# Differential attention heads mixed by the ratio of their sums, and weight splits issued later around them

## The chip, the core and the metric

The kernel runs on one core of a Trainium2 chip. TensorE multiplies 128x128 weights with streams of up to 512 columns into PSUM, VectorE and ScalarE do the element-wise work, GpSimd does some small products, SyncE issues most of the transfers. The metric is the time of one execution in device microseconds, median of several runs.

## The reference

Two transformer blocks on 256 tokens of width 1024, all in fp32. The first block (a feed-forward, sparse and stick-breaking attention, a feed-forward) is left as it is. In the second block the change touches the differential attention:

```python
def diff_attention(hn, w_qkv, w_o, lq1, lk1, lq2, lk2, subln_g, lambda_init, cos, sin):
    ...                                    # 8 heads, each with two queries and two keys of 64, a value of 128
    s = jnp.einsum('bqhcd,bkhcd->bhcqk', q_blk, k).astype(jnp.float32) * scale
    s = jnp.where(causal_mask(i, S)[None, None, None], s, -jnp.inf)
    p = jax.nn.softmax(s, axis=-1)
    a = p[:, :, 0] - lam * p[:, :, 1]
    ...                                    # o = a @ v
    o = rms_norm(o, subln_g, SUBLN_EPS) * (1.0 - lambda_init)
    return o.reshape(B, S, DIFF_V_WIDTH) @ w_o
```

The result is added to the residual h, and a squared-ReLU feed-forward follows. rms_norm divides by the root of the mean square plus an epsilon (1e-5 here), so a factor on a whole row drops out of it if the epsilon is scaled by the factor's square.

## The kernel before

Every weight matrix comes as a stream of units of 128x1024, two to a chunk of 1 MB. SyncE loads chunks into five slots (`raw`). A *split* step turns one unit into two parts that TensorE can multiply at its fp32r rate: ScalarE copies it rounded (`whi`), VectorE subtracts that from the unit (`wlo`). There are five places for split units, so unit w can only be split when unit w - 5 has been used. `feed` (L244) emits the splits that are possible at this point of the program, and with every second one the next load. While the list `hold` is not empty it emits none. Activations are kept as a high and a low part too (`n2hi`, `n2lo`), and a product takes three matmuls.

The program is a list of steps in one order, written out by Python; each engine runs its instructions of that list in order, and waits on semaphores for the others. Side work is put in between by a small planner (`Side`): `nudge` (L168) advances its clock and emits the next parts that are due, one part being the Python code between two `yield`s of a head.

In the differential stage a loop (L1210 to L1220) goes over the 8 heads and, in each, over the query and the key projection. A projection is a block of 24 matmuls with a nudge in its middle; then the *rope* step copies the result (ScalarE) and multiplies it by the cosine (GpSimd); then feed, then a nudge. The rope's end (a rotation on TensorE, a product and a sum on VectorE) comes with the next nudge. A head (`diff_head`, L1161) has four parts: masks, scores, maxima (VectorE), exponentials with their sums (ScalarE) and `diff_mix` (L2348, VectorE), which divides both exponentials by their sums and subtracts; the transposition of the mixed weights and its copy (ScalarE); the product with v, the squares (ScalarE), the variance (`rstd`), its root (GpSimd) and the scaling (`diff_scaled`, VectorE); the transposition of the result into a chunk of n2 (*part*: `n2hi` on ScalarE, `n2lo` on VectorE). In the loop, head h begins with the nudge behind key projection h+1; its second part comes behind key projection h+2, its third and fourth behind query projections h+3 and h+4. Heads 6 and 7 begin in the output stage.

The output stage is `rows_times` (L327) over the 8 units of `o_a`: unit n multiplies chunk n of n2, in four row steps (two halves of tokens i, two halves of columns f; three matmuls of 512 columns each). Its last three units (`LAST = 3`) are done by `last_units` (L300), with its own order of row steps; it asks for each chunk when it reaches it. From unit 5 on `hold` keeps the splits back. When the last unit has finished a bank (i, f), `x_add` (VectorE) adds it to h. `finish` (L617) then transposes h (`w_turn`), splits it into n1 (*part* again) and feeds the splits for the next stage, the feed-forward `mlp0`.

Of the kernel before, what the change touches and what calls it, by code (L numbers as in the profile page):

```python
# [8 lines left out]
P = 128  # L9
# [21 lines left out]
ALU = mybir.AluOpType  # L31
# [23 lines left out]
LAST = 3  # L55
# [138 lines left out]
def schedule():  # L194
# [16 lines left out]
    def stat(n=1):  # L211
        stats[0] += n
        assert stats[0] <= 400
        return stats[0] - n
# [82 lines left out]
        add("wide", b=b.at, free=b.free if ks[0] == 0 else [], w=w, ks=list(ks), ready=[parts.t[k] for k in ks],  # L297
            start=ks[0] == 0, stop=ks[-1] == 7, done="used" if ks[-1] == 7 else None)

    def last_units(names, meeting, cross, between=None):  # L300
        units, meets, done = [], [], [[None, None], [None, None]]
        order = [(n, 0, f) for n in range(LAST) for f in range(2)] + [(n, 1, f) for f in range(2) for n in range(LAST)]
        if not cross.halves:
            order = [(0, 0, 0), (0, 0, 1), (1, 0, 0), (1, 0, 1), (0, 1, 0), (2, 0, 0), (2, 0, 1), (1, 1, 0), (2, 1, 0),
                     (0, 1, 1), (1, 1, 1), (2, 1, 1)]
        for n, i, f in order:
            if n == len(units):
                if n and between is not None:
                    between()
                units.append(unit(names[n]))  # L310
                meets.append(meeting(n))
            act, ready = meets[n]
            ends = "used" if (i, f) == (1, 1) else "acc" if n == LAST - 1 else None
            add("row", i=i, f=f, w=units[n], act=act, ready=ready, free=[], start=False, stop=n == LAST - 1, done=ends)
            if ends == "used":
                t = release(units[n])
            elif ends:
                t = tick("acc")
            if n == LAST - 1:
                done[i][f] = t  # L320
                if not cross.halves:
                    cross.part(i, f, t)
                elif (i, f) == (0, 1):
                    cross.first(done[0])
        cross.second(done[1])

    def rows_times(names, chunks, parts, beside=None, cross=None, between=None, lead=None):  # L327

        def pair(k):
            while k not in parts.t:  # L330
                side.step()
            return (parts.name, k), parts.t[k]

        done, start = [[None, None], [None, None]], 0

        def unit_half(n, w, i, act, ready):
            last = n == len(names) - 1
            for f in range(2):
                ends = "used" if (i, f) == (1, 1) else "acc" if last else None
                add("row", i=i, f=f, w=w, act=act, ready=ready, free=fix[2 * i].free + fix[2 * i + 1].free if n == 0 else [],  # L340
                    start=n == 0, stop=last, done=ends)
                if ends == "used":
                    t = release(w)
                elif ends:
                    t = tick("acc")
                if last:
                    done[i][f] = t

        if lead is not None:
            units, start = [], 3  # L350
            for i in range(2):
                for n in range(start):
                    if i == 0:
                        units.append(unit(names[n]))
                    k, w = chunks[n], units[n]
                    hi, lo = parts.half[k, i]
                    late_x = n == 0
                    add("passes", i=i, w=w, act=(parts.name, k), hi=hi, lo=lo, late_x=late_x, start=n == 0,
                        free=[fix[2 * i + f].free for f in range(2)] if n == 0 else [[], []], done="used" if i else None)
                    if i:  # L360
                        release(w)
                        feed()
                    elif n == 1:
                        lead()
            if beside:
                beside()
        for n in range(start, len(names)):
            if cross is not None and n == len(names) - LAST:
                hold.append(n)
                return last_units(names[n:], lambda m: pair(chunks[n + m]), cross, between)  # L370
            act, ready = pair(chunks[n])
            w = unit(names[n])
            for i in range(2):
                unit_half(n, w, i, act, ready)
                if between is not None:
                    between()
            if beside:
                beside()
            feed()
        return done  # L380
# [527 lines left out]
    side = Side(5)  # L908
# [252 lines left out]
    def diff_head(hh):  # L1161
        parts, held = [], [banks.take(), banks.take()]
        add("diff_masks", banks=[b.at for b in held], free=[b.free for b in held])
        for c, b in enumerate(held):
            tk = tick("dfl")
            add("diff", hh=hh, c=c, b=b.at, q=t_q[hh], k=t_q[8 + hh], full=tk)
            ex = rooms.take()
            sm, t_e = softmax("bank", b.at, ex.at, ex.free, tk)
            banks.give(b, t_e)
            parts.append((ex, sm, t_e))  # L1170
        (x0, s0, t0), (x1, s1, t1) = parts
        r0, r1 = stat(2), stat(2)
        add("diff_mix", x0=x0.at, x1=x1.at, s0=s0, s1=s1, r0=r0, r1=r1, t0=t0, t1=t1, nl=lam_at, nl_t=t_nl, base=counts["dfm"])
        t = tick("dfm", 7)
        rooms.give(x1, t)
        yield 4
        pt, t = transpose_p(x0, [t])
        yield
        b, tk = times_v(pt, "vd", P, P * hh, [t, *t_vd])
        ov, ds, ssq = rooms.take(), rooms.take(), stat(2)  # L1180
        t = tick("dsq", 2)
        add("diff_square", b=b.at, full=tk, rooms=(ov.at, ds.at), free=[ov.free, ds.free], ssq=ssq)
        r, t_r = rstd(ssq, 2, P, 1e-5, t)
        add("diff_scaled", b=b.at, r=r, r_t=t_r, room=ov.at, free=ov.free)
        t_ov = tick("dov", 2)
        banks.give(b, t_ov)
        rooms.give(ds, t)
        yield 4
        b = banks.take()
        tk = tick("dot")  # L1190
        add("diff_turn", b=b.at, free=b.free, room=ov.at, after=t_ov)
        rooms.give(ov, tk)
        chunk_parts(n2, hh, b, tk, ("mod", 32), t_g8)
# [16 lines left out]
    for hh in range(8):  # L1210
        for g in (0, 8):
            if hh == 7:
                banks.retire(fix[2:4] if g else fix[0:2])
            b = banks.take()
            tk = block(b, 0, unit(("qk", g + hh)), n1, side.nudge)
            rope = roped(("kT", hh) if g else ("qT", hh), not g, b, tk, 1.0 if g else 0.125, by_r)
            next(rope)
            feed()
            side.nudge()
            side.soon(rope_end(g + hh, rope))  # L1220
    while banks.leaving:
        side.step(False)
    cross = Whole([(n1, ("cl", COLS["mlp_g"]), None, list)])
    rows_times([("o_a", k) for k in range(8)], range(8), n2, None, cross, between_halves)
    cross.finish()

    def norms_later(cross):
# [175 lines left out]

    "va", "vb", "wi", "kdup", "ki", "qka", "qkd", "relu", "score", "best", "sel", "max", "exp", "rcp", "ptc",
    "spb", "outa", "sta", "std", "stz", "ste", "outb", "tabd", "rpx", "rpy", "rps", "rpd", "lam", "lexp", "vd", "vda",
    "dfm", "dsq", "dov", "kn", "vm", "vma", "qna", "qnd", "lts",
)


# [676 lines left out]
def vector_program(nc, q, S, m, steps):  # L2086
# [9 lines left out]
    for st in steps:  # L2096
# [12 lines left out]
        elif kind == "rstd":  # L2109
            q.wait_ge(*st.after)  # L2110
            v, sums = m.stat(st.v, st.width), m.stat(st.ssq, st.width)
            if st.eps_t:
                q.wait_ge(*st.eps_t)
                e.scalar_tensor_tensor(v, sums, 1.0 / st.n, m.stat(st.eps), ALU.mult, ALU.add).then_inc(S["xv"], 1)
            else:
                e.tensor_scalar(v, sums, 1.0 / st.n, st.eps, ALU.mult, ALU.add).then_inc(S["xv"], 1)
        elif kind in ("root", "inverse"):
# [229 lines left out]
            times(m.vd[:, st.i, 0:512], m.bank(2 * st.i), m.stat(st.r)).then_inc(S["vd"], 1)  # L2347
        elif kind == "diff_mix":  # L2348
            x0, x1, n0 = m.wk[:, st.x0, :], m.wk[:, st.x1, :], st.base
            r0, r1 = m.stat(st.r0, 2), m.stat(st.r1, 2)  # L2350
            q.wait_ge(*st.t0)
            e.reciprocal(r0, m.stat(st.s0, 2)).then_inc(S["dfm"], 1)
            q.wait_ge(*st.t1)
            e.reciprocal(r1, m.stat(st.s1, 2)).then_inc(S["dfm"], 1)
            q.wait_ge("dfm", n0 + 2)
            q.wait_ge(*st.nl_t)
            times(r1, r1, m.stat(st.nl)).then_inc(S["dfm"], 1)
            for i in range(2):
                a, n = keys(i)
                times(x0[:, a:a + n], x0[:, a:a + n], m.stat(st.r0 + i)).then_inc(S["dfm"], 1)  # L2360
                q.wait_ge("dfm", n0 + 4 + 2 * i)
                e.scalar_tensor_tensor(x0[:, a:a + n], x1[:, a:a + n], m.stat(st.r1 + i), x0[:, a:a + n], ALU.mult,
                                       ALU.add).then_inc(S["dfm"], 1)
        elif kind == "diff_scaled":
# [210 lines left out]
```

## Time and profile before

| | |
|---|---|
| timed runs (us) | 1170.21, 1170.32, 1172.19; median 1170.32 |
| profiled execution | 1172.11 us, span 1170.8 us |
| TensorE matmul busy | 1133.5 us, 97% of the span |
| VectorE busy | 833.1 us, 71% |
| ScalarE busy | 629.2 us, 54% |
| GpSimd busy | 50.9 us, 4% |
| DMA | 231.12 MB, mean 197 GB/s |
| chain that ended last | TensorE 65%, VectorE 17%, ScalarE 8% |

The profile is one execution. Busy time is a sum over the whole span, so the share says what is worth little; what counts is which engine waits in a stage, and for whom. The times in the rows further down are microseconds from the span's start, and an idle time in brackets names the instruction whose end released the waiting one.

### The profile page before, as it was taken

How to read it: one execution, taken by the hardware profiler on the slowest of the kernel's cores; microseconds unless marked ns; L12 is line 12 of the kernel's file. 1: busy time of each engine (PE TensorE's matmuls, PEld its weight loads, DVE VectorE, ACT ScalarE, POOL GpSimd, SP SyncE). 2: the span in 40 equal slices, each digit the busy share in tenths (PEclk: the TensorE clock that was granted, in tenths of full speed). 3: DMA queues.
4: the chain of work that ended last, by engine and by line, in shares of the span. 5: the costliest groups of instructions: out<-in, count | busy, mean ns of one | idle time of the engine just before them, and what ended most of it. 6: DMA issues, size and time to landing. Idle time of an engine off the chain costs nothing.

```text
span 1170.8 us, 16873 instructions
## 1 busy us (share of the span) xinstructions
PE 1133.5 (97%) x6590; PEld 989.4 (85%) x6590; DVE 833.1 (71%) x1423; ACT 629.2 (54%) x1169; POOL 50.9 (4%) x69
## 2 busy tenths in 40 slices
PE   8999999989999999999999889999999989999997
PEld 7989898789987788888899778888888978888886
DVE  6888688877666766666778867666667766766665
ACT  6664254646656655555745445555446554654453
POOL 2200000000000000000011100000000100000000
PEclk9999999999999999999999999999999999999999
DMA  9989999673322566668362234555553524555530
GB/s 386 421 311 343 327 354 257 245 311 109 109 96 85 201 220 210 237 216 211 132 215 97 85 109 170 195 195 195 180 184 140 181 72 153 198 206 181 183 141 36
DMA packets 36993, 231.12 MB, mean 197 GB/s; under 512 B 6825, under 2 KB 8241, under 8 KB 9522
## 3 DMA queue, kind: packets, MB, share of 16 engines
q1 hardware_dynamic: 31536, 225.59, 55.4%
q10 hardware_dynamic: 5378, 4.45, 1.2%
q8 instruction: 53, 0.87, 0.3%
q14 instruction: 26, 0.21, 0.1%
HBM read 228.95 MB, written 1.07 MB: 196 GB/s over the span
## 4 chain that ended last, share of the span: by engine, by line
PE 65%; DVE 17%; ACT 8%; issue 4%; DMA 3%; POOL 2%; ACTq 0%; POOLq 0%; DVEq 0%
PE pacc L1576 33%; PE ps L1576 32%; DVE wlo L2094 7%; DVE raw L2107 3%; ACT whi L1849 3%; DMA gate_rows<-mod 2%; ACT wk L2032 1%; POOL st L2400 1%; DMA raw<-in_stream 1%; DVE st L2294 1%; ACT arena L1948 1%; ACT wk L1964 1%; DMA cl<-in_cols 1%; DVE h L2203 1%; DVE arena L2330 1%
## 5 line engine op out<-in xcount | busy, mean ns | idle before, releaser
L2094 DVE TENSOR_TENSOR wlo<-raw,whi 128x1024 fp32r<-128x1024 f32 x353 | 423.1, 1223 | 125.1 <-ACT whi L1849 124.8
L1576 PE MATMUL ps<-both,whi 128*128 128x256 f32 (+1 forms) x1712 | 458.4, 340 | 2.7 <-ACT wk L2032 1.3
L1849 ACT ACTIVATE whi<-raw 128x1024 fp32r<-128x1024 f32 x353 | 366.7, 1057 | 112.1 <-PE pacc L1576 40.2
L1576 PE MATMUL ps<-both,wlo 128*128 128x256 f32 x1256 | 352.4, 281 | 0.0
L1576 PEld LDWEIGHTS ps<-both,whi 128*128 128x128 f32 x1712 | 295.1, 190 | 43.3 <-issue 3.9
L1576 PEld LDWEIGHTS ps<-both,wlo 128*128 128x128 f32 x1256 | 237.9, 190 | 2.9
L1576 PE MATMUL pacc<-whi,both 128*128 128x512 f32 (+1 forms) x320 | 96.1, 386 | 4.3 <-DVE both L2212 2.8
L2107 DVE SCALAR_TENSOR_TENSOR raw<-raw,silu_c 128x1024 f32<-128x1024 f32 x72 | 89.8, 1255 | 4.4 <-DMA raw<-in_stream 4.4
L1576 PE MATMUL pacc<-whi,mhi 128*128 128x512 f32 x228 | 90.7, 398 | 0.0
L1849 ACT ACTIVATE sg<-ps 128x256 f32<-128x256 f32 x98 | 37.3, 381 | 98.8 <-PE ps L1576 95.3
L1576 PE MATMUL pacc<-whi,mlo 128*128 128x512 f32 x228 | 89.4, 392 | 0.0
L1576 PE MATMUL pacc<-wlo,mhi 128*128 128x512 f32 x228 | 89.1, 391 | 0.0
L1576 PE MATMUL pacc<-both,whi 128*128 128x256 f32 x384 | 76.1, 294 | 0.2 <-POOL both L2414 0.2
L1576 PEld LDWEIGHTS pacc<-whi,both 128*128 128x128 f32 x320 | 58.5, 188 | 18.2 <-DVE both L2212 4.4
L1576 PE MATMUL pacc<-whi,hhi 128*128 128x512 f32 x172 | 68.0, 395 | 0.0
L1576 PE MATMUL pacc<-whi,hlo 128*128 128x512 f32 x172 | 67.4, 392 | 0.0
L1576 PE MATMUL pacc<-wlo,hhi 128*128 128x512 f32 x172 | 67.2, 391 | 0.0
L2400 POOL TENSOR_TENSOR st<-st,mod 128x1 f32<-128x1 f32 (+1 forms) x35 | 20.3, 582 | 1005.0 <-DVE st L2119 814.3
L1576 PEld LDWEIGHTS pacc<-both,whi 128*128 128x128 f32 x384 | 61.3, 192 | 1.3 <-POOL both L2414 0.4
L2150 DVE TENSOR_TENSOR hm<-ps,sg 128x256 f32<-128x256 f32 x64 | 27.1, 423 | 44.9 <-ACT sg L1849 44.7
L1576 PE MATMUL pacc<-wlo,both 128*128 128x512 f32 (+1 forms) x160 | 58.1, 381 | 0.1
L1849 ACT ACTIVATE mhi<-hm 128x256 fp32r<-128x256 f32 x52 | 21.7, 418 | 60.2 <-DVE hm L2152 40.6
(283 smaller groups left out, 1532.4 us busy)
## 6 DMA issues: line engine op xcount, KB each, us to landing
raw<-in_stream SPq DMA_DIRECT2D x213, 1024.0 KB, 5.1
gates<-gate_rows ACTq DMA_DIRECT2D x3, 512.0 KB, 6.3
h<-in_x SPq DMA_DIRECT2D x2, 512.0 KB, 4.2
cst<-in_const ACTq DMA_DIRECT2D x1, 1024.0 KB, 4.9
arena<-bias_rows ACTq DMA_DIRECT2D x1, 1024.0 KB, 19.6
arena<-in_final_g SPq DMA_DIRECT2D x1, 512.0 KB, 6.0
out<-tmp SPq DMA_DIRECT2D x2, 256.0 KB, 2.1
out<-tmp ACTq DMA_DIRECT2D x2, 256.0 KB, 2.5
```

Of the source, the lines that this page charges most:

```text
L1576: return e.matmul(o, a, b, start=start, stop=stop)
L1849: return e.activation(o, a, ACT.Copy, **how)
L1948: e.activation(m.arena[:, 6144 + 512 * st.n:6656 + 512 * st.n], m.h[:, st.i, half(st.f)], ACT.Square, scale=D ** -0.5, accum_out=m.stat(st ...
L1964: t = e.activation(z, o, ACT.Identity, bias=m.factors(st.shift, k), scale=m.factors(st.scale, k))
L2032: e.activation(m.wk[:, st.dst, a:a + n], src[:, a:a + n], ACT.Exp, bias=m.stat(st.mx + i), accum_out=m.stat(st.sm + i)).then_inc(S["exp"], 1)
L2094: return e.tensor_tensor(o, a, hi.bitcast(F32), ALU.subtract)
L2107: e.scalar_tensor_tensor(src, src, 1.0, m.silu_c[:, :], ALU.mult, ALU.mult, accum_out=m.adac[:, k:k + 1]).then_inc(S["ada"], 1)
L2150: e.tensor_tensor(u, m.bank(st.b)[:, 0:T], m.sg[:, st.m, :], ALU.add).then_inc(S["sums"], 1)
L2203: e.scalar_tensor_tensor(o, a, m.stat(st.r), o, ALU.mult, ALU.add).then_inc(S["xnew"], 1)
L2294: e.tensor_reduce(m.stat(st.mx + i), src[:, a:a + n], AX_X, ALU.max, negate=True).then_inc(S["max"], 1)
L2330: e.tensor_tensor(to[r, 2 * n + c, :], x[r, :], y[r, :], ALU.add).then_inc(S["rpd"], 1)
L2400: e.tensor_tensor(m.stat(r, width), m.stat(v, width), ex, ALU.pow).then_inc(S["xr"], 1)
```

## The change

Four things are done. `diff_mix` no longer divides both parts by their sums: it leaves the first one as it is and adds the second one times (-lambda) x (sum of the first / sum of the second); the row is then larger by the first sum, so the epsilon of the following normalization is multiplied by the sum's square. In the projection loop the nudge comes ahead of the feed. In the output stage (`late`) the splits are held from unit 3 on, and three are emitted behind the last head's chunk. And the last three units run in turn, four row steps each.

```diff
+        if late:
+            order = [(n, i, f) for n in range(LAST) for i in range(2) for f in range(2)]
...
+        def last_pair(m):
+            meets = pair(chunks[n + m])
+            if late and m == LAST - 1:
+                hold.clear()
+                feed(limit=3)
+                hold.append(n)
+            return meets
+
         for n in range(start, len(names)):
+            if late and n == LAST:
+                hold.append(n)
             if cross is not None and n == len(names) - LAST:
                 hold.append(n)
-                return last_units(names[n:], lambda m: pair(chunks[n + m]), cross, between)
+                return last_units(names[n:], last_pair, cross, between, late)
...
             next(rope)
+            side.nudge()
             feed()
-            side.nudge()
             side.soon(rope_end(g + hh, rope))
...
-    rows_times([("o_a", k) for k in range(8)], range(8), n2, None, cross, between_halves)
+    rows_times([("o_a", k) for k in range(8)], range(8), n2, None, cross, between_halves, late=True)
...
-        r, t_r = rstd(ssq, 2, P, 1e-5, t)
+        r, t_r = rstd(ssq, 2, P, eps, t, t_eps)
...
         elif kind == "diff_mix":
             x0, x1, n0 = m.wk[:, st.x0, :], m.wk[:, st.x1, :], st.base
-            r0, r1 = m.stat(st.r0, 2), m.stat(st.r1, 2)
-            q.wait_ge(*st.t0)
-            e.reciprocal(r0, m.stat(st.s0, 2)).then_inc(S["dfm"], 1)
+            r1, s0 = m.stat(st.r1, 2), m.stat(st.s0, 2)
             q.wait_ge(*st.t1)
             e.reciprocal(r1, m.stat(st.s1, 2)).then_inc(S["dfm"], 1)
+            q.wait_ge(*st.t0)
+            e.scalar_tensor_tensor(m.stat(st.eps, 2), s0, 1e-5, s0, ALU.mult, ALU.mult).then_inc(S["dfe"], 1)
+            q.wait_ge("dfm", n0 + 1)
+            q.wait_ge(*st.nl_t)
+            e.scalar_tensor_tensor(r1, r1, m.stat(st.nl), s0, ALU.mult, ALU.mult).then_inc(S["dfm"], 1)
             q.wait_ge("dfm", n0 + 2)
-            q.wait_ge(*st.nl_t)
-            times(r1, r1, m.stat(st.nl)).then_inc(S["dfm"], 1)
             for i in range(2):
                 a, n = keys(i)
-                times(x0[:, a:a + n], x0[:, a:a + n], m.stat(st.r0 + i)).then_inc(S["dfm"], 1)
-                q.wait_ge("dfm", n0 + 4 + 2 * i)
                 e.scalar_tensor_tensor(x0[:, a:a + n], x1[:, a:a + n], m.stat(st.r1 + i), x0[:, a:a + n], ALU.mult,
                                        ALU.add).then_inc(S["dfm"], 1)
```

## Rows read from the trace of the kernel before

**Rows 1.** Timeline of TensorE: start, us, what [idle before, releaser].
```profile
646.18 1.55 PE L1576 MATMUL ps<-arena 128*128 128x128 f32 x8
...
654.16 0.70 PE L1576 MATMUL pacc<-sg,cst 128*128 128x256 f32 x2 [0.83 <-ACT sg L1849]
...
664.11 0.47 PE L1576 MATMUL ps<-both,whi 128*128 128x256 f32 x2 [1.27 <-ACT wk L2032]
...
670.97 0.50 PE L1576 MATMUL pacc<-whi,n2hi 128*128 128x512 f32 x1 [1.18 <-DVE wk L2091]
...
694.17 0.48 PE L1576 MATMUL pacc<-whi,n2hi 128*128 128x512 f32 x1 [2.33 <-DVE n2lo L2178]
...
699.14 0.47 PE L1576 MATMUL pacc<-whi,n2hi 128*128 128x512 f32 x1 [1.18 <-DVE n2lo L2178]
```

**Rows 2.** Timeline of VectorE over one head, from one scaling to the next.
```profile
648.44 0.61 DVE L2091 TENSOR_SCALAR wk<-pacc,st 128x128 f32<-128x128 f32 x2 [0.80 <-POOL st L2400]
...
650.32 1.23 DVE L2094 TENSOR_TENSOR wlo<-raw,whi 128x1024 fp32r<-128x1024 f32 x1
651.46 1.15 DVE L2294 TENSOR_REDUCE st<-ps 128x1 f32<-128x128 f32 x4
...
653.86 0.17 DVE L2354 RECIPROCAL st<-st 128x2 f32<-128x2 f32 x1 [0.64 <-ACT wk L2032]
...
654.20 0.80 DVE L2091 TENSOR_SCALAR wk<-wk,st 128x128 f32<-128x128 f32 x1
655.03 0.35 DVE L2362 SCALAR_TENSOR_TENSOR wk<-wk,st 128x128 f32<-128x128 f32 x1
655.30 0.35 DVE L2091 TENSOR_SCALAR wk<-wk,st 128x256 f32<-128x256 f32 x1
655.68 0.48 DVE L2362 SCALAR_TENSOR_TENSOR wk<-wk,st 128x256 f32<-128x256 f32 x1
...
659.38 0.61 DVE L2091 TENSOR_SCALAR wk<-pacc,st 128x128 f32<-128x128 f32 x2 [0.81 <-POOL st L2400]
```

**Rows 3.** Timeline of ScalarE behind the exponentials: the rope copy, the split's copy.
```profile
653.71 0.39 ACT L1849 ACTIVATE sg<-pacc 128x256 f32<-128x256 f32 x1
653.98 1.07 ACT L1849 ACTIVATE whi<-raw 128x1024 fp32r<-128x1024 f32 x1
```

**Rows 4.** Timeline of GpSimd: the rope's cosine product.
```profile
654.18 0.73 POOL L2422 TENSOR_TENSOR hm<-sg,arena 128x256 f32<-128x256 f32 x1 [5.08 <-ACT sg L1849]
```

**Rows 5.** DMA issues, 600 to 706 us: count, KB, median us to landing.
```profile
raw<-in_stream SPq DMA_DIRECT2D x10, 1024.0 KB, 4.9
```

**Rows 6.** Timeline of VectorE in the output stage: split, low half of chunk 6, last addition.
```profile
692.41 1.22 DVE L2094 TENSOR_TENSOR wlo<-raw,whi 128x1024 fp32r<-128x1024 f32 x1
693.55 0.48 DVE L2178 SCALAR_TENSOR_TENSOR n2lo<-ps,mod,n2hi 128x256 fp32r<-128x256 f32 x1
...
704.31 0.69 DVE L2197 TENSOR_TENSOR h<-h,pacc 128x512 f32<-128x512 f32 x1 [1.41 <-PE pacc L1576]
```

**Rows 7.** Timeline of TensorE at the stage's end: h is turned, the next stage begins.
```profile
704.11 0.60 PE L1714 MATMUL ps<-cst,h 128*128 128x128 f32 x4
...
704.88 0.60 PE L1714 MATMUL ps<-cst,h 128*128 128x128 f32 x4
...
706.32 0.47 PE L1576 MATMUL ps<-both,whi 128*128 128x512 f32 x1 [0.30 <-DVE both L2178]
```

**Rows 8.** Timeline of ScalarE: the high half of chunk 7.
```profile
698.00 0.47 ACT L1849 ACTIVATE n2hi<-ps,mod 128x256 fp32r<-128x256 f32 x1 [5.65 <-PE ps L1818]
```

**Rows 9.** Busy time by stretch: length, TensorE busy, granted clock, DMA; middle row: all engines.
```profile
251.45:254.80 3.35, 3.35 (x15) 0.50 0.71 220
...
659.00:670.00 11.00, 9.52 (x69) 8.58 (x67) 8.80 (x22) 5.53 (x18) 2.19 (x4) 1.00 0.26 95
...
695.00:698.75 3.75, 2.96 (x9) 0.54 0.00 0
```

**Rows 10.** Timeline of TensorE ahead of the first of these stretches.
```profile
248.71 0.30 PE L1745 MATMUL ps<-cst,tmp 128*128 128x128 f32 x1 [1.97 <-DVE tmp L2248]
```

More of the change, by code:

```diff
@@ L298, in wide_block, with last_units @@
             start=ks[0] == 0, stop=ks[-1] == 7, done="used" if ks[-1] == 7 else None)
-    def last_units(names, meeting, cross, between=None):
+    def last_units(names, meeting, cross, between=None, late=False):
         units, meets, done = [], [], [[None, None], [None, None]]
@@ L325, in last_units, with rows_times @@
         cross.second(done[1])
-    def rows_times(names, chunks, parts, beside=None, cross=None, between=None, lead=None):
+    def rows_times(names, chunks, parts, beside=None, cross=None, between=None, lead=None, late=False):
         def pair(k):
@@ L1171, in diff_head @@
         (x0, s0, t0), (x1, s1, t1) = parts
-        r0, r1 = stat(2), stat(2)
-        add("diff_mix", x0=x0.at, x1=x1.at, s0=s0, s1=s1, r0=r0, r1=r1, t0=t0, t1=t1, nl=lam_at, nl_t=t_nl, base=counts["dfm"])
-        t = tick("dfm", 7)
+        r1, eps = stat(2), stat(2)
+        add("diff_mix", x0=x0.at, x1=x1.at, s0=s0, s1=s1, r1=r1, eps=eps, t0=t0, t1=t1, nl=lam_at, nl_t=t_nl, base=counts["dfm"])
+        t, t_eps = tick("dfm", 4), tick("dfe")
         rooms.give(x1, t)
@@ L1405 @@
     "spb", "outa", "sta", "std", "stz", "ste", "outb", "tabd", "rpx", "rpy", "rps", "rpd", "lam", "lexp", "vd", "vda",
-    "dfm", "dsq", "dov", "kn", "vm", "vma", "qna", "qnd", "lts",
+    "dfm", "dfe", "dsq", "dov", "kn", "vm", "vma", "qna", "qnd", "lts",
 )
@@ L2113, in vector_program @@
                 q.wait_ge(*st.eps_t)
-                e.scalar_tensor_tensor(v, sums, 1.0 / st.n, m.stat(st.eps), ALU.mult, ALU.add).then_inc(S["xv"], 1)
+                e.scalar_tensor_tensor(v, sums, 1.0 / st.n, m.stat(st.eps, st.width), ALU.mult, ALU.add).then_inc(S["xv"], 1)
             else:
```

## The prediction

> **What bounds the kernel now.** I read four views: the page (TensorE busy 97% of the span), then TensorE's waits between 600 and 706 us, then the order of work on VectorE and ScalarE in one head, then the clock by stretch. TensorE carries nearly everything, so the change can only win where TensorE stands still. In the two stages that it touches (the heads with their projections, 600 to 667, and the output rows, 668 to 704) it does so six times for more than 0.3 us: twice 0.83 (one of them stands in the rows) and 1.27 in the projections of the later heads, 1.18 in the first output unit, 2.33 and 1.18 ahead of the chunks of the last two heads [rows 1]: 7.6 us in all. In the first heads it never waits.
>
> The first four come from VectorE. One head is 659.38 - 648.44 = 10.94 us of its queue, almost without a pause [rows 2]. TensorE needs 10.94 - 0.83 = 10.1 for the same head [rows 1, 2], so VectorE falls behind by some 0.8 a head from the first heads on, until TensorE has used up its lead. Then TensorE waits for the rope copy at 653.71, which stands on ScalarE behind four exponentials [rows 3], and these wait for VectorE's maxima. The reader is to see that TensorE's own 10.1 is the floor: a faster VectorE gives back the waits and no more.
>
> **The ratio of sums.** Today a head takes two reciprocals, one small product and, for each half, a wide product and a wide sum. From the second reciprocal (653.86) to the end of the last sum (655.68 + 0.48) that is 2.30 us; the first reciprocal lies ahead of the 0.64 wait in front of the second and costs nothing [rows 2]. The change keeps one reciprocal, adds two small instructions (the scaled epsilon, the ratio) and drops both wide products. Two small ones take 654.20 - 653.86 = 0.34, so three take 0.5; the first sum 0.27 to the next instruction, the last 0.48 [rows 2]: 1.25. Gain about 1.0 a head. Nearly half of it is no arithmetic: the product of 128 columns took 0.80 where that of 256 took 0.35, because it met GpSimd's 0.73 us product, which had begun at 654.18 [rows 2, 4]. The variance step swaps one small instruction for another: nothing. Its new wait on the epsilon is met several us before, so nothing queues behind it.
>
> **Splits behind the head's step.** Per projection the feed issues ScalarE's copy (1.07), VectorE's difference (1.14 to the next instruction) and, every second time, one load on SP [rows 2, 3]. All of it moves behind what the nudge emits; none is added. On VectorE the difference at 650.32 goes from ahead of the maxima to behind the mix, so maxima and exponentials come 1.14 earlier; the other one of the head goes behind the scaling of the head before. On ScalarE the copy of 1.07 now stands between the exponentials and the rope copy that TensorE waits for: 1.14 won, 1.07 lost. It also starts GpSimd's product 1 us later, when the mix is done. The loads wait for the differences and go up to 4 us later; ten of them took 4.9 us each in 106 us [rows 5] and run five chunks ahead, which covers them; without that cover TensorE would wait up to 4 us once. VectorE's head becomes 10.94 - 1.0 = 9.9, below TensorE's 10.1. So it no longer falls behind, and the waits of 0.83, 0.83 and 1.27 go, 2.9 us. The 1.18 goes too: TensorE comes 2.9 earlier, but the scaling that it waited for (L2091) is 1.0 a head earlier over the five heads ahead of it. Together **-4.1 us**, bounds -2.5 (a good third stays) and -4.2.
>
> **Output stage.** From the fourth unit on no split is emitted until head 7's chunk is. At 692.41 the difference of such a split stands ahead of chunk 6's low half (693.55) [rows 6]; without it the 2.33 shrinks to the 1.18 that chunk 7 shows [rows 1]: **-1.15**. That floor is the transposing, ScalarE's copy and VectorE's difference in a row. The new order puts all four row steps of a unit together, so a unit's rows (12 matmuls; 21 took 704.11 - 699.14 = 4.97, so 2.8 us [rows 1, 7]) cover the head behind it, and the wait ahead of chunk 7 stays 1.18.
>
> Then comes the bill. Before, seven row steps follow chunk 7's arrival at 699.14, and TensorE begins the next stage at 706.32, 7.18 later [rows 1, 7]. After, four steps follow; three, 2.1 us, have been done earlier, so the arrival itself moves back by 2.1. And three splits stand ahead of the four additions to h. ScalarE begins chunk 7's high half 1.14 before the rows [rows 1, 8]; 0.4 later the first split's copy of 1.07 begins, then three differences of 1.14 follow: the additions start 0.3 + 3.4 = 3.7 after the first row, though the first bank is done after some 0.8. Four additions of 0.70 (0.69 at 704.31 [rows 6]) start at 3.7, 4.4, 5.1, 5.8 and end at 6.5. The end of the third (5.8) releases the second half's transpositions; from their start to the next stage's first matmul it took 706.32 - 704.88 = 1.44 [rows 7], to which a transposition and the handing over add 0.25. So TensorE resumes 7.5 after the first row, against 7.18: 2.1 + 0.3 = **+2.4 us**. Of the splits two are taken from output units and one from the next stage, where TensorE was fully busy: nothing is won there.
>
> Sum without the clock: -4.1 - 1.15 + 2.4 = **-2.85 us**.
>
> **The clock.** Behind the 2.33 us wait the granted clock was at the lower level, 1.2 GHz, in most of 695.0 to 698.75: 0.54 on the mean over 2.96 busy us, so 2.96 x 0.46 = 1.4 us of work was lost [rows 9]. It was there from 251.45 to 254.8 too, behind a wait of 1.97 and another short one [rows 9, 10]. In 659 to 670, with the wait of 1.27, it stayed at 2.4 GHz [rows 1, 9]. So with 1.18 twice the fall at 695 goes: -1.4. But after the change TensorE stands still for 1.7 us ahead of the first addition and, between groups of transpositions, for some 2.9 of 4.7 us in all, which is nearer to the case at 248.71. A fall there is likelier than not (7 in 10), runs into the next stage's matmuls and costs 0.4 to 1.7, say 1.2. Net -0.2, bounds -1.4 (no new fall) and +1.7 (a new one, and none before in the faster executions).
>
> **The base.** The profiled execution took 1172.11 (span 1170.8), one timed run 1172.19, the other two 1170.2 and 1170.3. The median is 1.8 below the profiled one; it may be that those two lacked the fall at 695. Against the profiled execution the sum gives 1172.11 - 2.85 - 0.2 = 1169.1; against the median 1170.32 - 2.85 - 0.2 = **1167.3 us**, which I take.
>
> **The rivals.**
> 1. Forecast, 1166.2 to 1168.4: chance 0.5.
> 2. The meeting with GpSimd stays. If the later rope product falls on the moved difference or on the sums, the 0.45 (0.80 - 0.35) stays in each head, VectorE needs 10.4 against 10.1, and its lag uses up TensorE's lead again in the last heads: about 2 of the 4.1 come back, 1169.3. For it: the instruction next to GpSimd's was held until GpSimd's ended [rows 2, 4]. Against it: the copy that starts GpSimd's product comes 1 us later. Chance 0.25. The Trainium skill (GPSIMD Engine Reference, Key points) says that GpSimd shares its SBUF interfaces with VectorE and collides with instructions in a 2-port mode or with two SBUF inputs. By that rule the sums and the differences, which have two SBUF inputs, are as exposed as the products that go, and the gain would be 0.5 a head instead of 1.0; the rows show only a product held.
> 3. The clock does not fall after the additions, or the faster executions had the fall at 695 too: 1170.32 - 2.85 - 1.4 = 1166.1, with both a little less; 1165.9. Chance 0.19.
> 4. Slower: the copy that TensorE waits for now stands behind a split. Place: ScalarE, between the exponentials and the rope copy, in every head. Price: 1.07 a head [rows 3], if the maxima don't come earlier. It decides when something other than VectorE's queue holds the maxima, the scores for instance: then the 0.83 becomes 1.9 in each of six heads, 6.4 more, and with -1.15 + 2.4 the time is about 1178; with half of that, 1174. Against it: the scores end at 646.18 + 1.55 = 647.7, 3.7 before the maxima at 651.46 [rows 1, 2]. Chance 0.06.
>
> **How the numbers follow.** A measurement tells about 0.2%, 2.3 us, from no change, so faster means below 1168.0. Of case 1 some three quarters lie below (0.37); with case 3: 0.56. Same: 0.13 of case 1, and case 2: 0.38. Slower: 0.06. The range leaves out the far tails of cases 3 and 2, and case 4: 1165.4 to 1169.9.
>
> **What would show it.** Right: no wait of TensorE over 0.3 us from 640 to 672; a mix of about 1.25 us; two waits of 1.2 ahead of chunks 6 and 7; the clock full until the last row; three differences and four additions on VectorE without a gap, and TensorE resuming some 7.5 us after chunk 7's first row. Wrong: the wait for the rope copy still there (case 2 or 4), additions that are not held by the splits, or a new wait in the output rows, for instance on head 7's mixed weights, which by my count come 1.6 us ahead of TensorE.

## The result, and the profile after

| | before | after |
|---|---|---|
| timed runs, median (us) | 1170.69 (1170.21 to 1174.15) | 1164.18 (1162.86 to 1169.32) |
| ratio, 95% interval | | 0.9946 [0.9925, 0.9967] |
| profiled execution, its span | 1172.11, 1170.8 | 1162.86, 1161.5 |
| TensorE / VectorE / ScalarE / GpSimd busy (us) | 1133.5 / 833.1 / 629.2 / 50.9 | 1132.9 / 826.1 / 632.0 / 57.5 |

The kernel became 6.5 us faster. 1167.3 was forecast, with 1165.4 as the lower end, so the sign was right and the size less than half of what came.

The two profiled executions differ by 9.25 us, but 3.2 of that lie ahead of the changed stages: the first rope rotation begins at 598.77 before and at 595.54 after, behind the same code. That stretch also differs between profiles of variants in which it is the same (595.08 to 603.26). The text therefore measures from this rotation. Up to the first matmul of `mlp0` it is 706.32 - 598.77 = 107.55 us before and 696.62 - 595.54 = 101.08 after: **-6.47**, close to the difference of the medians (-6.51). From there to the end after takes 0.4 us more. Line numbers after are 10 to 12 higher.

**The heads.** TensorE's timeline of after (columns as in [rows 1]). No idle time is left from 640 to 672, and the first output unit, at 661.40, starts without the 1.18 of [rows 1].

```profile
638.65 0.60 PE L1588 MATMUL ps<-sg,cst 128*128 128x256 f32 x2
...
640.75 0.60 PE L1588 MATMUL ps<-causalr,identr 128*128 128x384 f32 x2
641.19 1.47 PE L1588 MATMUL ps<-arena 128*128 128x128 f32 x8
...
647.99 0.28 PE L1588 MATMUL ps<-both,wlo 128*128 128x256 f32 x1
648.11 0.60 PE L1588 MATMUL pacc<-sg,cst 128*128 128x256 f32 x2
...
650.21 0.60 PE L1588 MATMUL ps<-causalr,identr 128*128 128x384 f32 x2
...
657.57 0.60 PE L1588 MATMUL ps<-sg,cst 128*128 128x256 f32 x2
...
661.40 0.58 PE L1588 MATMUL pacc<-whi,n2hi 128*128 128x512 f32 x1
```

The masks (`causalr,identr`) mark the heads: 650.21 - 640.75 = 9.46 us from one to the next; the pair ahead, at 631.29, gives the same. Before it was 656.53 - 645.60 = 10.93. Rows of before not shown so far, from the same stretch of a head:

```profile
645.60 0.59 PE L1576 MATMUL ps<-causalr,identr 128*128 128x384 f32 x2
...
653.04 0.28 PE L1576 MATMUL ps<-both,wlo 128*128 128x256 f32 x1
...
656.53 0.59 PE L1576 MATMUL ps<-causalr,identr 128*128 128x384 f32 x2
```

VectorE of after over the head, then GpSimd:

```profile
640.64 0.61 DVE L2103 TENSOR_SCALAR wk<-pacc,st 128x128 f32<-128x128 f32 x2 [0.80 <-POOL st L2411]
641.16 1.22 DVE L2106 TENSOR_TENSOR wlo<-raw,whi 128x1024 fp32r<-128x1024 f32 x1
...
643.74 1.15 DVE L2306 TENSOR_REDUCE st<-ps 128x1 f32<-128x128 f32 x4
646.14 0.17 DVE L2364 RECIPROCAL st<-st 128x2 f32<-128x2 f32 x1 [1.25 <-ACT wk L2044]
...
646.60 0.75 DVE L2373 SCALAR_TENSOR_TENSOR wk<-wk,st 128x128 f32<-128x128 f32 x2
647.27 1.22 DVE L2106 TENSOR_TENSOR wlo<-raw,whi 128x1024 fp32r<-128x1024 f32 x1
...
650.63 0.61 DVE L2103 TENSOR_SCALAR wk<-pacc,st 128x128 f32<-128x128 f32 x2 [0.81 <-POOL st L2411]
```

```profile
641.17 1.80 POOL L2433 TENSOR_TENSOR hm<-sg,arena 128x256 f32<-128x256 f32 x1 [0.56 <-ACT sg L1861]
647.41 1.67 POOL L2433 TENSOR_TENSOR hm<-sg,arena 128x256 f32<-128x256 f32 x1 [4.44 <-ACT sg L1861]
```

The mix goes from 646.14 to 647.35, 1.21 us (2.30 in [rows 2]), and the head is 650.63 - 640.64 = 9.99.

**The output stage.** TensorE, VectorE, and a stretch with its clock (length, busy time and count of PE, PEld, DVE, ACT, POOL, the granted clock, the DMA share, GB/s). These answer to [rows 1, 6, 7, 9].

```profile
684.92 0.47 PE L1588 MATMUL pacc<-whi,n2hi 128*128 128x512 f32 x1 [1.18 <-DVE n2lo L2190]
...
689.35 0.48 PE L1588 MATMUL pacc<-whi,n2hi 128*128 128x512 f32 x1 [1.18 <-DVE n2lo L2190]
...
693.81 0.66 PE L1726 MATMUL ps<-cst,h 128*128 128x128 f32 x4 [1.43 <-DVE h L2209]
...
696.62 0.47 PE L1588 MATMUL ps<-both,whi 128*128 128x512 f32 x1 [0.25 <-DVE both L2190]
```

```profile
688.72 0.48 DVE L2190 SCALAR_TENSOR_TENSOR n2lo<-ps,mod,n2hi 128x256 fp32r<-128x256 f32 x1 [3.94 <-ACT n2hi L1861]
689.66 3.50 DVE L2106 TENSOR_TENSOR wlo<-raw,whi 128x1024 fp32r<-128x1024 f32 x3 [0.46 <-ACT whi L1861]
693.07 2.47 DVE L2209 TENSOR_TENSOR h<-h,pacc 128x512 f32<-128x512 f32 x4
```

```profile
692.00:704.00 12.00, 10.15 (x59) 7.98 (x58) 10.73 (x21) 5.99 (x13) 0.00 (x0) 1.00 0.52 185
```

The wait ahead of chunk 6 has fallen from 2.33 to 1.18, the three differences and four additions stand one behind the other, and TensorE begins `mlp0` 7.27 us after chunk 7's first row (called the resume below). The granted clock is at its upper level (2.4 GHz) in this stretch and in the rest of the stage.

### The profile page after: what moved, and what is told of

Read it like the earlier page. It is cut to its first block, busy times and chain, and to the rows that moved or that the text cites. A ratio compares the mean times of both kernels' runs of the same rounds, so it can differ in the third digit from the quotient of the medians.

```text
span 1161.5 us, 16865 instructions
## 1 busy us (share of the span) xinstructions
PE 1132.9 (98%) x6590; PEld 991.5 (85%) x6590; DVE 826.1 (71%) x1407; ACT 632.0 (54%) x1169; POOL 57.5 (5%) x69
## 4 chain that ended last, share of the span: by engine, by line
PE 80%; DVE 11%; ACT 6%; issue 2%; DMA 1%; POOL 1%; SPq 0%; ACTq 0%; DVEq 0%; POOLq 0%
PE ps L1588 41%; PE pacc L1588 38%; DVE wlo L2106 4%; ACT whi L1861 2%; DVE raw L2119 1%; DMA raw<-in_stream 1%; ACT wk L2044 1%; ACT arena L1960 1%; ACT wk L1976 1%; POOL st L2411 1%; DVE h L2215 1%; DVE st L2306 1%; ACT arena L1861 0%; DVE tmp L2103 0%; DVE both L2190 0%
## 5 line engine op out<-in xcount | busy, mean ns | idle before, releaser
L1588 PE MATMUL pacc<-both,wlo 128*128 128x256 f32 x192 | 53.2, 282 | 0.0
```

The source lines that it names most:

```text
L1588: return e.matmul(o, a, b, start=start, stop=stop)
```

## The experiments

All numbers in one table; the texts behind it say what each run was for. *Heads* is the time from the first rope rotation to the last head's masks, *output* from there to the first matmul of `mlp0`, both in one profile; the first two columns are the length of a head on VectorE (scaling to scaling) and on TensorE (masks to masks) in the later heads. Each ratio is to executions of before that were taken beside the variant's. Their medians differ: 1170.69 for after, 1169.90 for the mix, the nudge, the output stage, and mix and nudge; 1172.52 for the repeats of mix and nudge and of two splits, and for the last row; 1170.21 for the others. So ratios can be compared between rows, medians only within such a group.

| kernel | VectorE's head | TensorE's head | heads | output | median us | ratio to before [95%] |
|---|---|---|---|---|---|---|
| before | 10.94 | 10.93 | 79.02 | 28.53 | 1170.69 | |
| the mix alone | 10.21 | 10.09 | 75.32 | 29.77 | 1166.95 | 0.9975 [0.996, 0.999] |
| the nudge ahead of the feed alone | 10.90 | 10.88 | 77.99 | 29.81 | 1170.58 | 1.0003 [0.999, 1.0017] |
| the output stage alone | 10.93 | 10.92 | 79.01 | 28.33 | 1171.46 | 1.0013 [0.9999, 1.0028] |
| mix and nudge | 9.99 | 9.46 | 72.77 | 27.27 | 1162.61 | 0.9933 [0.9915, 0.9951] |
| the same again | | 9.46 | 72.77 | 27.27 | 1163.17 | 0.9928 [0.9904, 0.9952] |
| after | 9.99 | 9.46 | 72.76 | 28.32 | 1164.18 | 0.9946 [0.9925, 0.9967] |
| after again | | 9.46 | 72.76 | 28.32 | 1164.64 | 0.995 [0.993, 0.997] |
| mix and nudge, padded | 11.30 | 11.30 | 80.10 | 31.73 | 1174.18 | 1.0043 [1.0026, 1.006] |
| two splits behind chunk 6 | 10.00 | 9.46 | 72.77 | 26.12 | 1162.07 | 0.9922 [0.9901, 0.9943] |
| the same again | | 9.46 | 72.77 | 26.11 | 1162.16 | 0.9921 [0.9895, 0.9947] |
| no split behind chunk 7 | 10.00 | 9.46 | 72.77 | 30.27 | 1167.28 | 0.9974 [0.9962, 0.9986] |
| chunks 6 and 7 asked for earlier | 10.00 | 9.46 | 72.77 | 23.52 | 1158.35 | 0.9889 [0.9864, 0.9914] |

**1. The mix alone.** Only `diff_mix`, its epsilon and the variance step are changed; feed and output stage are those of before.

> Only the mix by the ratio of sums; splits and output stage as before. In the changed kernel VectorE's head takes 10.0 us (10.94 before) and TensorE's own head 9.46 us, not the 10.1 of the prediction, so VectorE lagged by 1.47 us a head before and lags by 0.5 after. Theory A (TensorE gives back what VectorE's lag cost, up to its own 9.46): with the mix alone the rope copy starts GpSimd's product at the old place, so the first sum is still held until that product ends; the mix takes some 1.6 us instead of 2.3, VectorE's head some 10.25, half of the stage's loss comes back: 2.5 to 3.5 us faster, ratio 0.997 to 0.998, and a wait for the rope copy remains in the late heads. Rival B (the order of the splits made TensorE's stream denser, and the mix only helps VectorE): under 1 us.

Measured: 1166.95 us, 0.9975. VectorE's head fell by 0.73 instead of 1.0. VectorE and GpSimd of this run show why:

```profile
649.86 1.13 DVE L2373 SCALAR_TENSOR_TENSOR wk<-wk,st 128x128 f32<-128x128 f32 x2
```

```profile
649.71 0.73 POOL L2433 TENSOR_TENSOR hm<-sg,arena 128x256 f32<-128x256 f32 x1 [5.07 <-ACT sg L1861]
```

The products that used to meet GpSimd's are gone, and now the sums stand in their place and are held: 1.13 where after has 0.75. Waits of 0.36 and 0.91 stay in TensorE's heads, and 0.47 in the first output unit. This is what theory A expected. Of the 3.70 us that the heads won, 1.24 are lost again in the output stage, where the clock's fall was deeper (see the last section).

**2. The nudge ahead of the feed alone.**

```diff
             next(rope)
-            feed()
             side.nudge()
+            feed()
```

> Only the nudge ahead of the splits in the projection loop. Theory A: the wide product no longer meets GpSimd's product (0.80 becomes 0.28), VectorE's head is 10.4 instead of 10.94, 2 to 3 us faster, ratio 0.9975 to 0.9985. Rival B: 4 to 5 us faster, most of the gain. Rival C (the split's copy of 1.07 us ahead of the rope copy is not paid for): slower by 1 to 3 us, with a longer wait of TensorE for the rope copy.

Measured: 1.0003, no change. VectorE, then GpSimd:

```profile
638.53 0.28 DVE L2091 TENSOR_SCALAR wk<-wk,st 128x128 f32<-128x128 f32 x1
...
639.50 0.96 DVE L2362 SCALAR_TENSOR_TENSOR wk<-wk,st 128x256 f32<-128x256 f32 x1
```

```profile
639.46 0.73 POOL L2422 TENSOR_TENSOR hm<-sg,arena 128x256 f32<-128x256 f32 x1 [6.03 <-ACT sg L1849]
```

The product that had been held in [rows 2] takes 0.28 instead of 0.80, but GpSimd's, a microsecond later, now meets the last wide sum, which takes 0.96 instead of 0.48. VectorE's head stays at 10.90 and not at theory A's 10.4. Waits of 0.63, 0.64 and 0.28 for the rope copy stay in the heads, 0.20, 0.30 and 0.30 ahead of the scores and 0.61 in the first output unit. The heads are 1.03 us shorter all the same, but the output stage is 1.28 longer, 0.78 of it a wait for head 7's mix and 0.3 a deeper fall of the clock.

**3. The output stage alone.** `late=True` in the call of `rows_times`; `diff_mix` and the loop of before.

> Only the output stage: splits held from unit 3, three of them behind the last head's chunk, last units in turn; heads as before. By the traces of before and after the stage from the first wait to the next stage's first matmul takes 35.35 us before, of which 1.4 us are lost to the clock at half, and 35.22 after, so theory A expects +1.3 us without the clock and -0.1 where before has the fall: ratio 0.9995 to 1.001, no change that can be measured. Rival (the stage's new order gives a good part of the 6 us): 2 us faster or more.

Measured: 1.0013. Both waits ahead of chunks 6 and 7 are 1.17, the resume is 705.97 - 698.70 = 7.27 after chunk 7's first row, as in the whole change, and the heads are as long as before. The stage gains 0.2 in the profile, all of it by the clock (below), and nothing in the median.

**4. Mix and nudge, with the output stage of before**, twice.

```diff
-    rows_times([("o_a", k) for k in range(8)], range(8), n2, None, cross, between_halves, late=True)
+    rows_times([("o_a", k) for k in range(8)], range(8), n2, None, cross, between_halves)
```

> Mix and splits behind the head's step, output stage as before. Theory A: the whole gain of the heads, 6.3 us by the two traces (4.8 up to the last transposition in the projections, 1.5 in the first output unit), with the wait ahead of chunk 6 (2.33 us) and the fall of the clock behind it still there: ratio 0.9940 to 0.9955, as fast as the whole change within 1 us. If the output stage's part is needed for the gain: 0.997 or slower.

> Ratio of sums and swapped nudge with the output stage as before, once more. If the changed output stage costs 1.3 us without the clock, this stands between the whole change (0.995) and the variant with two splits behind chunk 6 (0.992): ratio 0.993 to 0.9945. If the whole change's output stage is free, it is at 0.995 with it.

Measured: 1162.61 and 1163.17, ratios 0.9933 and 0.9928 where the whole change has 0.9946 and 0.995. The intervals overlap; that the whole change is the slower one rests on the profiles (output 27.27 against 28.32). The expectation had kept the fall of the clock behind the wait of 2.33, which did not come: the granted clock was 1.00 from 684 to 696, and a stretch of it stands below the rows.

```profile
685.25 0.47 PE L1588 MATMUL pacc<-whi,n2hi 128*128 128x512 f32 x1 [2.33 <-DVE n2lo L2190]
...
688.96 0.47 PE L1588 MATMUL pacc<-whi,n2hi 128*128 128x512 f32 x1 [1.17 <-DVE n2lo L2190]
...
696.15 0.47 PE L1588 MATMUL ps<-both,whi 128*128 128x512 f32 x1 [0.30 <-DVE both L2190]
```

```profile
687.00:690.00 3.00, 1.83 (x10) 1.30 (x9) 0.55 (x2) 0.47 (x1) 0.00 (x0) 1.00 0.00 0
```

The whole gain in the heads is here: 72.77, as after. Alone the two edits took 3.70 and 1.03 off the heads; together 6.25. Together VectorE's sums are over (647.35 in after) when GpSimd's product begins (647.41), and what this meets then is the split's difference, which isn't held: 1.22 us, while the product takes 1.67 to 1.80.

**5. Padding in the mix** of the kernel of experiment 4, to see whether it is VectorE's total or the order that counts. The sums are useless work on a room that is free by then.

```diff
...
+            for n, width in enumerate((384, 256)):
+                q.wait_ge("dfm", n0 + 4 + n)
+                e.scalar_tensor_tensor(x1[:, 0:width], x1[:, 0:width], 1.0, x0[:, 0:width], ALU.mult, ALU.add).then_inc(S["dfm"], 1)
...
```

> The ratio and the swapped nudge, output stage as before, and in each head's mix two more sums of 384 and 256 columns on a room that is free by then: useless work, about 0.9 us on VectorE per head. Theory A (the gain is VectorE's head, 10.0 us, at about TensorE's own 9.5; the order is nothing by itself): the head is 10.9 again, the waits of TensorE for the rope copy return, the whole gain in the heads goes: ratio 0.998 to 1.001, 5 to 8 us above the same kernel without the padding. Rival B (the later splits set TensorE free, VectorE's total is not what counts): no wait over 0.3 us in the heads, ratio 0.996 or below.

Measured: 1174.18 us, 1.0043, in the ratio 0.011 (some 13 us) above the kernel without it, more than expected. The profile is of the longest execution (1180.98); 7 us of its excess lie ahead of the heads, so that the stage is what counts. VectorE, GpSimd, TensorE:

```profile
659.05 0.75 DVE L2373 SCALAR_TENSOR_TENSOR wk<-wk,st 128x128 f32<-128x128 f32 x2
659.83 1.44 DVE L2377 SCALAR_TENSOR_TENSOR wk<-wk 128x384 f32<-128x384 f32 x2
```

```profile
659.85 1.13 POOL L2437 TENSOR_TENSOR hm<-sg,arena 128x256 f32<-128x256 f32 x1 [6.03 <-ACT sg L1861]
```

```profile
650.74 0.60 PE L1588 MATMUL ps<-causalr,identr 128*128 128x384 f32 x2
...
659.83 0.70 PE L1588 MATMUL pacc<-sg,cst 128*128 128x256 f32 x2 [0.63 <-ACT sg L1861]
662.04 0.60 PE L1588 MATMUL ps<-causalr,identr 128*128 128x384 f32 x2
...
693.01 0.55 PE L1791 MATMUL ps<-cst,wk 128*128 128x128 f32 x3 [1.72 <-DVE wk L2377]
```

The padding costs 1.36 us a head (0.9 expected; it runs beside GpSimd's product), VectorE's head is 11.30, and TensorE's takes the same length, with the wait for the rope copy back and one of 0.70 ahead of the scores. So the order sets nothing free by itself; VectorE's total does. Of the 11.8 us that the stage lost, 7.33 are the heads, 1.72 a new wait for head 7's padded mix, and 2.5 the clock.

**6. After once more, with two variants of the output stage beside it.** The first issues two splits behind chunk 6, where VectorE stands idle for 3.94 us in after, instead of three behind chunk 7; the second issues none there.

```diff
...
-            if late and m == LAST - 1:
+            if late and m == LAST - 2:
                 hold.clear()
-                feed(limit=3)
+                feed(limit=2)
                 hold.append(n)
```

> The changed kernel once more, beside the variants below on one chip. Ratio 0.994 to 0.996 to the kernel before, about 1163 to 1165 us; stage from the first rope rotation to the first matmul of mlp0 about 101 us.

> The whole change, but two splits behind head 6's chunk instead of three behind head 7's. Theory A (the three splits hold the four additions, 1.3 us in all, and VectorE idles ahead of chunk 7): the additions start with the banks, TensorE resumes about 5.0 us after chunk 7's first row instead of 7.3, so 2.2 us less than the whole change, ratio 0.992 to 0.993, about 1162. Rival B (the additions don't bind, the next stage's own splits do): TensorE waits in the first units of mlp0 for a low part instead, within 0.7 us of the whole change.

> The variant with two splits behind chunk 6 once more, on one chip with the two others of this call. Ratio 0.991 to 0.994, about 1162 us.

> The whole change, but no split at all between the fourth output unit and the end of the stage: the splits come behind the additions. Theory A (the first two units of mlp0 need their low parts when TensorE resumes): the additions come early, yet TensorE waits for a low part in mlp0's first units, 1 to 2 us slower than the whole change, ratio 0.995 to 0.997. Rival B (the splits behind the chunk buy nothing): TensorE resumes 2.2 us earlier and doesn't wait again, ratio 0.992 to 0.993.

Measured: 1164.64 for after, 1162.07 and 1162.16 for the two splits behind chunk 6, 1167.28 without early splits. VectorE and TensorE of the two splits behind chunk 6:

```profile
686.28 2.36 DVE L2106 TENSOR_TENSOR wlo<-raw,whi 128x1024 fp32r<-128x1024 f32 x2 [0.46 <-ACT whi L1861]
...
691.36 2.79 DVE L2209 TENSOR_TENSOR h<-h,pacc 128x512 f32<-128x512 f32 x4 [1.12 <-PE pacc L1588]
```

```profile
690.39 0.48 PE L1588 MATMUL pacc<-whi,n2hi 128*128 128x512 f32 x1 [1.18 <-DVE n2lo L2190]
...
695.47 0.47 PE L1588 MATMUL ps<-both,whi 128*128 128x512 f32 x1 [0.30 <-DVE both L2190]
```

The additions wait for the banks and no longer for the splits, and `mlp0` begins 695.47 - 690.39 = 5.08 after chunk 7's first row instead of 7.27: 2.2 us, as theory A said. The medians differ by 2.6, with intervals that overlap. Without any early split the additions are as early, yet TensorE then waits for a low part:

```profile
699.74 0.79 PE L1584 MATMUL ps<-both,whi 128*128 128x512 f32 x1 [4.45 <-DVE wlo L2102]
```

```profile
699.74:705.70 5.96, 5.96 (x19) 5.08 (x20) 4.49 (x4) 2.47 (x3) 0.00 (x0) 0.50 0.84 287
```

It begins 9.23 after chunk 7's first row, 1.96 later than after, and the clock was at 1.2 GHz for the next 5.96 us, which the expectation had not counted. The median is 2.6 us above after's, with intervals that just overlap. The profile's loss, 1.96 and some 3 by the clock, is more than that, so the median execution may have less of it. Some splits ahead of the additions are thus needed, and two where VectorE is idle do better than three where it isn't. The number and the place were changed together; which of them counts was not separated.

**7. Chunks 6 and 7 asked for earlier**, in the kernel with two splits behind chunk 6. The wait of 1.18 is what is left in front of each chunk, and the scaled heads lie ready 2.4 and 4.8 us before they are transposed.

```diff
...
                 units.append(unit(names[n]))
-                meets.append(meeting(n))
+                meets.append(asked[n] if n in asked else meeting(n))
+            if late and n + 1 < LAST and (i, f) == (1, 0):
+                asked[n + 1] = meeting(n + 1)
...
```

> As the variant with two splits behind chunk 6, and chunks 6 and 7 are asked for in the middle of the unit ahead (between its second and third row step) instead of behind it. Theory A (the two waits of 1.18 are only the transposition, ScalarE's copy and VectorE's difference in a row; the scaled head lies ready 2.4 us and 4.8 us earlier): both waits go, but chunk 7's parts stand behind the two splits on ScalarE and VectorE, up to 0.4 stays: 1.9 to 2.4 us less than the variant, ratio 0.9900 to 0.9915. Rival B (something else holds the chunks, the scaling or the splits): a wait of 1 us or more ahead of chunk 6 or 7, ratio within 0.0008 of the variant.

Measured: 1158.35 us, 0.9889, the fastest of all; output 23.52 against 26.12.

```profile
681.86 0.38 PE L1832 MATMUL ps<-cst,wk 128*128 128x128 f32 x2
...
683.48 0.38 PE L1832 MATMUL ps<-cst,wk 128*128 128x128 f32 x2
683.61 0.47 PE L1590 MATMUL pacc<-whi,n2hi 128*128 128x512 f32 x1
...
686.64 0.48 PE L1590 MATMUL pacc<-whi,n2hi 128*128 128x512 f32 x1
...
691.72 0.47 PE L1590 MATMUL ps<-both,whi 128*128 128x512 f32 x1 [0.30 <-DVE both L2192]
```

Chunk 6's transposition (681.86) now stands in the middle of unit 5, two row steps ahead of its first row (683.61). Chunk 7's (683.48) stands earlier than the edit asks: behind unit 5, a whole unit ahead of its first row (686.64), presumably because the nudge between the units already finds it due. So this run does not show what half a unit would do for chunk 7. No wait is listed ahead of either chunk. The profile gives 2.6 us, a little more than expected; the median 3.8, with intervals that overlap.

## Why the prediction was right or wrong

Against the runs the terms of the sum were:

| step | predicted | measured |
|---|---|---|
| heads and first output unit | -4.1 (bounds -2.5, -4.2) | **-6.26** |
| chunk 6's wait | -1.15 | -1.15 |
| three splits ahead of the additions, order of the units | +2.4 | +2.2 |
| clock | -0.2 (bounds -1.4, +1.7) | **-1.25** |
| sum | -3.05 | -6.46 |

**The step that failed: "TensorE needs 10.94 - 0.83 = 10.1 for the same head."** It needs 9.46. The idle time that the timeline names is not all that is lost in a head. Set side by side, the wait itself costs 654.16 - 653.04 = 1.12 from the last matmul to the rotation, where after has 648.11 - 647.99 = 0.12: 1.00 for a listed 0.83. Around it are delays that no bracket names: the rotation to the next matmul 0.35 (0.24 after), the masks to the scores 646.18 - 645.60 = 0.58 [rows 1] (0.44 after), and in the same way 0.08, 0.11 and 0.06 at other places of the head, 1.5 us in all. The number was to be had, nearly, from the trace of before: masks of its first heads, with the lead still there, are 9.24 apart (no chunk's transposition among them yet) and 9.58. I read the wait and took it off the period, instead of reading a period without a wait.

This made the term too small. Masks against masks, before lost 0.13 up to the fourth, 1.48 and 1.47 up to the fifth and the sixth, and 3.17 in the stretch to the seventh (18.22 us against 15.05), in which the waits of 1.27 and 1.18 stand: 6.25. "The waits and no more" was no bound. The second term that was off is the clock (below): -1.25 for -0.2. By the terms of the sum, this one alone gives 1166.2 us, inside the stated range, the heads alone 1165.1, just below it, and both 1164.1; the median is 1164.18.

**VectorE's head below TensorE's: wrong as put, right in effect.** VectorE's head was forecast as 9.9 and is 9.99; the mix 1.25, is 1.21. But 9.99 is not below TensorE's 9.46, so VectorE still falls behind, by 0.5 a head. ScalarE's rope copies of the query projections in after show the lead (the time from the copy's start to TensorE's use of it) melting:

```profile
636.95 0.39 ACT L1861 ACTIVATE sg<-ps 128x256 f32<-128x256 f32 x1
...
646.94 0.39 ACT L1861 ACTIVATE sg<-pacc 128x256 f32<-128x256 f32 x1
...
656.91 0.39 ACT L1861 ACTIVATE sg<-ps 128x256 f32<-128x256 f32 x1
```

They stand 638.65 - 636.95 = 1.70, then 1.17, then 657.57 - 656.91 = 0.66 ahead of the rotations that use them. Where TensorE waits, the distance is 654.16 - 653.71 = 0.45 [rows 1, 3]. So 0.2 us of lead is left when the projections end, and by this count, an estimate, one more head would have brought the waits back. That the waits went is thus luck: the prediction had not counted how many heads the lead lasts. That is also why the two halves are worth more together: at 10.21 the first loss comes between the fifth and the sixth masks (10.09 for 9.46), at 10.90 between the fourth and the fifth, at 9.99 nowhere.

**The meeting with GpSimd (rival 2)** exists, as experiments 1 and 2 show: each edit alone only moves it, to the sums or to the last sum. It was right that the later copy clears the mix in the whole change, though by 0.06 us (647.35 to 647.41). The rival's condition, a product that falls on the moved difference, came true all the same; its price for VectorE did not. The Trainium skill (GPSIMD Engine Reference, Key points) counts instructions with two SBUF inputs among those that collide, and the held sums agree (1.13 for 0.75, 0.96 for 0.48). Beside the difference, which also has two SBUF inputs, VectorE kept its 1.22, and GpSimd's product went from 0.73 [rows 4] to 1.67 and 1.80.

**The slower rival (4)**, a rope copy held behind a split, did not come about: the maxima are earlier by about as much as the split costs. In experiment 2, counted from the first rope rotation, the maxima that stand at 651.46 in [rows 2] come 1.09 us earlier than before, and the rope copy behind them 0.14 earlier.

**The output stage** went by its steps. Chunk 6 has its 1.18. From the last head's masks to its first row it is 16.62 us against 16.38, though 1.15 of waiting is gone: 1.39 more work; from there to chunk 7's 4.43 against 3.71 at the full clock: 0.72; together the three row steps (2.1 forecast). The resume is at 7.27 against 7.18 (7.5 forecast; the additions follow each other 0.59 apart and not 0.70). That makes +2.2. Its price without the clock is 28.32 - 27.27 = 1.05, against the same heads with the old output stage (1.25 forecast), and the ratios of experiments 4 and 6 stand in the same order, with intervals that overlap.

**The clock.** The fall behind the 2.33 us wait is gone, as forecast. But it is gone in experiment 4 too, where that wait is still 2.33, so the shorter wait isn't shown to be what removed it. The new fall behind the additions, which I gave 7 in 10, came in none of the three profiles that have them (after twice, experiment 3). Rival 3, 1165.9, was right in this and so the nearest; that it came so near is luck in part, for it had the same small term for the heads. What the old fall costs can be read against experiment 4, where the same 2.33 stands and the clock stays up: 3.71 us from chunk 6's first row to chunk 7's and 7.19 on to `mlp0`, against 4.97 and 7.18 before [rows 1, 7], so 1.25.

**The base.** The medians differ by 6.51, the stage by 6.47 with the old fall in it and by 5.2 without. This speaks for the fall in the median execution too, and against the guess that the faster runs lacked it. It doesn't settle it: the interval of the ratio, 3.9 to 8.8 us, holds both. The profiles differ by another 3.2 us in the unchanged code ahead.

## What to carry to other kernels

Take a waiting engine's own period from a stretch of the trace where it has no wait, or from start-to-start times of matched rows; the period less the listed wait was too long here, by 0.6 us of 9.5. When an engine is to be relieved, compare its period with that floor and count how many periods its lead lasts: a lag that the lead outlasts costs nothing, and two measures that each leave too much lag can be worth less one by one (3.70 and 1.03) than together (6.25). Work that is pulled ahead of the end of a stage belongs where its engine stands idle, and a transposition belongs so far ahead of the rows that need it that its copy and difference are done in time, here half a unit for one chunk and a whole one for the other.

## What the runs showed of the hardware

GpSimd's product of 128x256 took 0.73 us where nothing held it, and 1.67 to 1.80 beside VectorE's 128x1024 difference of two SBUF operands, which kept its 1.22; beside the short products and sums of the mix it was VectorE's instruction that was held (0.80 for 0.28, 0.96 for 0.48, 1.13 for 0.75). In each of these pairs the one that had begun first kept its time: the difference 0.01 and 0.14 us ahead of GpSimd's product, GpSimd's product 0.02 to 0.15 ahead of the held ones.

A wait of 2.33 us ahead of chunk 6 was followed by 1.2 GHz in the profiles of before and of experiments 1, 2 and 5 (1.25, 2.5, 1.6 and 2.5 us lost against experiment 4, from chunk 6's first row to `mlp0`), and by no fall in the two profiles of experiment 4. Only the latter had no waits in the heads before. In experiment 3, with the waits in the heads and only 1.17 ahead of chunk 6, there was no fall either (granted clock 1.00 from 690 to 710). So the fall behind chunk 6's wait stood only where both were; with one to four profiles of a kind, and other things changed beside, that this is the reason isn't shown.
